# A transformer encoder layer on eight cores: a six-slot ring for gathered rows, a later residual, and attention values with tokens on partitions

## The edit

Three things are changed. (1) Gather n goes to slot n % 6 of the six slots that follow the stream's last position in the ring of nine, in place of n % 9 of all nine; the slots of the last three tiles of the stream are not used by gathers. The first six gathers wait for the stream's tiles in their slots, and every later one for the user of the gather six before it. (2) The residual (two VectorE operations, with the waits for `pg` and `ple`) moves from ahead of the loop over u to behind its 17th dot product. (3) The values `nv` are made with tokens on partitions: the first 128 tokens as two 128 x 512 products, the 32 far ones as four 32 x 256 products in four groups of partitions. The 16 transposes go, the product with the probabilities has tokens on its output partitions, and its result is copied, turned by two transposes and given the bias of the values there.

```diff
+ROWS_RING = 6
...
+        def rows_slot(n, a=0, b=TILE):
+
+            return slot(GATHERS + n % ROWS_RING, a, b)
...
             for n in range(2 * SLOTS):
 
-                if n < RING:
+                if n < ROWS_RING:
                     pool.wait_ge(tile_used, GATHERS + n - RING + 1)
-                elif n < SLOTS + RING:
-                    pool.wait_ge(hidden_done, n - RING + 1)
+                elif n < SLOTS + ROWS_RING:
+                    pool.wait_ge(hidden_done, n - ROWS_RING + 1)
                 else:
-                    pool.wait_ge(rows_used, n - SLOTS - RING + 1)
+                    pool.wait_ge(rows_used, n - SLOTS - ROWS_RING + 1)
...
+                    if m == "nv":
+
+                        for n in range(2):
+                            a = j * (D // 2) + n * FW
+                            mm(bank(n), h_t[:, kk * T:kk * T + P], slot(pos, a, a + FW), kk == 0, last)
+                        for q in range(FOLD):
+                            a = j * (D // 2) + q * FAR_V
+                            ins = mm(bank(2, 0, FAR_V, FAR * q, FAR * (q + 1)), h_t[:, kk * T + P:kk * T + NEAR],
+                                     slot(pos, a, a + FAR_V), kk == 0, last)
+                        continue
...
-            def na_turn_values():
-
-                pe.wait_ge(heavy_act, 3)
-                pe.wait_ge(heavy_dve, 3)
-                for fb in range(KB):
-                    pe.transpose(bank(fb // 4, fb % 4 * P, (fb % 4 + 1) * P), na_vt[:, fb * NEAR:fb * NEAR + P], ident)
-                for fb in range(KB):
-                    ins = pe.transpose(bank(2 + fb // 4, fb % 4 * P, (fb % 4 + 1) * P, 0, FAR),
-                                       na_vt[:, fb * NEAR + P:(fb + 1) * NEAR], ident)
-                ins.then_inc(na_v_turned, 1)
...
+            def na_out_turned():
+                wait_short_taken(pe, "na_out")
+                turn("na_out_t", nq, 2)
...
             first = AT["nv", 7] + 2
-            after[first].append(na_turn_values)
-            after[first + 3].append(na_values)
+            after[first + 2].append(na_values)
+            after[first + 3].append(na_out_turned)
...
                     if m == "pa":
-                        wait_short_taken(pe, "na_out")
+                        wait_short_taken(pe, "na_out_t")
...
-            wait_light_taken(dve, "pg")
-            dve.wait_ge(tile_used, DONE["ple"])
-            line.step(dve.tensor_tensor(rest[:], sig_a[:], bank(LIGHT_BANK["ple"]), ALU.mult))
-            line.step(dve.scalar_tensor_tensor(out=rest[:], in0=h2[:], scalar=ALPHA, in1=rest[:], op0=ALU.mult, op1=ALU.add))
-
-
             wait_short_taken(dve, f"rows{FOLD - 2}")
             wait_short_taken(dve, f"rows{FOLD - 1}")
+
+            def residual():
+
+                wait_light_taken(dve, "pg")
+                dve.wait_ge(tile_used, DONE["ple"])
+                line.step(dve.tensor_tensor(rest[:], sig_a[:], bank(LIGHT_BANK["ple"]), ALU.mult))
+                line.step(dve.scalar_tensor_tensor(out=rest[:], in0=h2[:], scalar=ALPHA, in1=rest[:], op0=ALU.mult,
+                                                   op1=ALU.add))
...
             for g in range(SLOTS):
-                pos = GATHERS + g
-                dve.wait_ge(gathered[pos % RING], 16 * (g // RING + 1))
-                dve.scalar_tensor_tensor(out=slot(pos), in0=slot(pos), scalar=1.0, in1=rows, op0=ALU.mult, op1=ALU.mult,
+                dve.wait_ge(gathered[g % ROWS_RING], 16 * (g // ROWS_RING + 1))
+                dve.scalar_tensor_tensor(out=rows_slot(g), in0=rows_slot(g), scalar=1.0, in1=rows, op0=ALU.mult, op1=ALU.mult,
                                          accum_out=hidden[:, g:g + 1]).then_inc(hidden_done, 1)
                 if g == SLOTS // 2:
+                    residual()
                     expert_weights(0)
             expert_weights(1)
```

More of the change, by code:

```diff
@@ L49 @@
 FAR = NEAR - P
+FAR_V = NA_W // FOLD
 C_NQ, C_NK, C_NV = 0, NA_W, 2 * NA_W
@@ L108 @@
          [f"att_h{n}" for n in range(KC // 4)] +
-         ["norm", "na_s0", "na_s1", "na_p0", "na_p1", "o_t", "na_out", "m_t", "a_sum", "a_var", "h2_t"] +
+         ["norm", "na_s0", "na_s1", "na_p0", "na_p1", "o_t", "na_out", "na_out_t", "m_t", "a_sum", "a_var", "h2_t"] +
          [f"rows{n}" for n in range(FOLD)] +
@@ L210, in encoder_layer @@
         att_h = decay[:, 0:KC * P]
-        na_v = logs[:, 0:2 * NA_W]
+        na_v = logs[:, 0:NA_W + FAR_V]
         na_s = logs[:, 2 * NA_W:2 * NA_W + 4 * NEAR]
-        na_pt = logs[:, 3 * NA_W:3 * NA_W + 8 * P]
-        na_vt = k_t[:, 0:KB * NEAR]
+        na_pt = logs[:, 3 * NA_W:3 * NA_W + 5 * P]
         key_t = xn[:, 0:HP * NKEYS]
@@ L258, in slot @@
             return ring[p0:p1, s + a:s + b]
+        def rows_slot(n, a=0, b=TILE):
+            return slot(GATHERS + n % ROWS_RING, a, b)
         landed = [sem(f"tile_landed_{n}") for n in range(RING)]
-        gathered = [sem(f"rows_gathered_{n}") for n in range(RING)]
+        gathered = [sem(f"rows_gathered_{n}") for n in range(ROWS_RING)]
         x_landed = [sem(f"x_landed_{n}") for n in range(2 * BLOCKS)]
@@ L278, in encoder_layer @@
         gg_sig, a_sig, b_sig, rms_done = (sem(n) for n in ("gla_gate_sig", "sig_a_ready", "sig_b_ready", "rms_done"))
-        na_max, na_exp, na_probs, na_v_turned, na_v_act, na_v_dve = (sem(n) for n in (
-            "na_max", "na_exp", "na_probs", "na_v_turned", "na_v_act", "na_v_dve"))
+        na_max, na_exp, na_probs = sem("na_max"), sem("na_exp"), sem("na_probs")
         gains_done = sem("gains_done")
@@ L367, in _ @@
             for n in range(2 * SLOTS):
-                if n < RING:
+                if n < ROWS_RING:
                     pool.wait_ge(tile_used, GATHERS + n - RING + 1)
-                elif n < SLOTS + RING:
-                    pool.wait_ge(hidden_done, n - RING + 1)
+                elif n < SLOTS + ROWS_RING:
+                    pool.wait_ge(hidden_done, n - ROWS_RING + 1)
                 else:
-                    pool.wait_ge(rows_used, n - SLOTS - RING + 1)
+                    pool.wait_ge(rows_used, n - SLOTS - ROWS_RING + 1)
                 g = n % SLOTS
                 pool.indirect_dma_start(
-                    out=slot(GATHERS + n), out_offset=None, in_=peer_u if n < SLOTS else peer_v,
+                    out=rows_slot(n), out_offset=None, in_=peer_u if n < SLOTS else peer_v,
                     in_offset=bass.IndirectOffsetOnAxis(ap=experts[:, g:g + 1], axis=0),
-                ).then_inc(gathered[(GATHERS + n) % RING], 16)
+                ).then_inc(gathered[n % ROWS_RING], 16)
         @block.tensor
@@ L578, in na_turn @@
             def na_turn(jb):
-                name, keys_n = f"na_p{jb}", P if jb == 0 else FAR
+                name = f"na_p{jb}"
                 pe.wait_ge(na_probs, 1)
                 short_free(pe, name)
+                n = short_bank(name)
                 for g in range(4):
-                    a = g * NEAR + jb * P
-                    ins = pe.transpose(bank(short_bank(name), g * P, (g + 1) * P, 0, keys_n), na_s[:, a:a + keys_n], ident)
-                ins.then_inc(short_done, 1)
-            def na_turn_values():
-                pe.wait_ge(heavy_act, 3)
-                pe.wait_ge(heavy_dve, 3)
-                for fb in range(KB):
-                    pe.transpose(bank(fb // 4, fb % 4 * P, (fb % 4 + 1) * P), na_vt[:, fb * NEAR:fb * NEAR + P], ident)
-                for fb in range(KB):
-                    ins = pe.transpose(bank(2 + fb // 4, fb % 4 * P, (fb % 4 + 1) * P, 0, FAR),
-                                       na_vt[:, fb * NEAR + P:(fb + 1) * NEAR], ident)
-                ins.then_inc(na_v_turned, 1)
+                    a = g * NEAR
+                    if jb == 0:
+                        ins = pe.transpose(bank(n, g * P, (g + 1) * P), na_s[:, a:a + P], ident)
+                        continue
+                    for c in range(FOLD):
+                        r = slice(OWN * c, OWN * (c + 1))
+                        ins = mm(bank(n, g * OWN, (g + 1) * OWN, r.start, r.stop), na_s[r, a + P:a + NEAR], ident[r, r],
+                                 True, True)
+                ins.then_inc(short_done, 1)
             def na_values():
@@ L601, in na_values, with head @@
                 wait_short_taken(pe, "na_p1")
-                pe.wait_ge(na_v_act, 1)
-                pe.wait_ge(na_v_dve, 1)
+                pe.wait_ge(heavy_act, 3)
+                pe.wait_ge(heavy_dve, 3)
                 short_free(pe, "na_out")
                 n = short_bank("na_out")
[L606 to L614, removed]
+                def head(g, c):
+                    return bank(n, g * NA_DIM, (g + 1) * NA_DIM, OWN * c, OWN * (c + 1))
+                for g in range(4):
+                    for c in range(FOLD):
+                        h, p = 4 * c + g, (g % 2 * 2 + g // 2) * P + c * OWN
+                        mm(head(g, c), na_pt[:, p:p + OWN], na_v[:, h * NA_DIM:(h + 1) * NA_DIM], g == 0, False)
```

(27 more changed lines are left out.)

## What the kernel has to compute

```python
# neighbourhood attention: 16 heads of 64, each query sees a window of keys
probs = softmax(scores + bias)            # rows sum to 1
y_na  = einsum(probs, v_win)              # v = h @ w_in[nv] + b_in[nv]
# PEER: 8 heads x 16 experts for each token; u and v are 16384 x 2048
hid = jnp.einsum('td,ted->te', xt, u[et])
w = gt * jax.nn.gelu(hid, approximate=False)
y_c = jnp.einsum('te,ted->td', w, v[et])
ple = (p[i] @ w_ple[i]) * jax.nn.sigmoid(h @ w_ple_gate[i])
h = layer_norm(DEEPNORM_ALPHA * h + y_c + ple, ln_b_g[i], ln_b_b[i])
```

## The kernel as it stood

| | |
|---|---|
| median of 3 runs | 788.62 us (788.01 to 792.58) |
| profiled execution | 786.74 us |
| its span, slowest core | 784.8 us (cores: 779.1 to 784.8) |
| TensorE matmul busy | 522.6 us (67%) |
| VectorE busy | 145.5 us (19%) |
| ScalarE busy | 64.4 us (8%) |
| GpSimd busy | 89.6 us (11%) |
| DMA | 259.73 MB, mean 331 GB/s |

### One profiled run, no edit

One profiled execution on the slowest core, in us unless ns is written; L12 is line 12 of the kernel. 1 busy time (PEld: TensorE's weight loads), 2 busy tenths in 40 slices (PEclk: granted clock), 3 DMA queues, 4 the chain that ended last, 5 costly groups with the idle time before them and its releaser, 6 DMA issues.

```text
span 784.8 us, 6519 instructions; the slowest of 8 cores (779.1 to 784.8 us)
## 1 busy us (share of the span) xinstructions
PE 522.6 (67%) x2874; PEld 241.8 (31%) x2874; DVE 145.5 (19%) x241; ACT 64.4 (8%) x114; POOL 89.6 (11%) x71
## 2 busy tenths in 40 slices
PE   2899999998999687769956667665421000165664
PEld 2445565654777454546501001111000000000000
DVE  3212000003111010001000001006205997600001
ACT  2243111000020020011000001001000000000000
POOL 0000000000000000000000000000114886222310
PEclk9977888888789989979665556656555555555555
DMA  8999998999999999999999999999998999999995
GB/s 258 341 344 343 325 334 266 321 346 347 347 323 340 348 345 336 334 342 348 345 328 338 344 349 339 333 347 349 339 326 301 320 346 345 343 340 329 341 345 206
DMA packets 36555, 259.73 MB, mean 331 GB/s; under 512 B 4240, under 2 KB 4368, under 8 KB 5424
## 3 DMA queue, kind: packets, MB, share of 16 engines
q1 hardware_dynamic: 27056, 190.81, 71.9%
q0 software_dynamic: 9472, 68.52, 25.7%
HBM read 259.05 MB, written 0.26 MB: 330 GB/s over the span
## 4 chain that ended last, share of the span: by engine, by line
DMA 55%; PE 33%; POOL 4%; ACT 3%; DVE 3%; issue 1%; SPq 0%; POOLq 0%; DVEq 0%; ACTq 0%
PE psum L384 32%; DMA weight_ring<-peer_v,expert_index 13%; DMA weight_ring<-w_in 12%; DMA weight_ring<-peer_wq 7%; DMA weight_ring<-w_out 6%; DMA weight_ring<-w_ple 5%; POOL weight_ring L376 4%; DMA weight_ring<-w_ple_gate 3%; DMA weight_ring<-peer_u,expert_index 3%; DMA weight_ring<-w_proj_b 3%; DMA weight_ring<-w_proj_a 2%; DMA x_normed<-x_in 1%; DVE weight_ring L1173 1%; DVE decay_logs L936 1%; DVE decay_logs L941 1%
## 5 line engine op out<-in xcount | busy, mean ns | idle before, releaser
L384 PE MATMUL psum<-h_features,weight_ring 128*128 128x160 f32 (+2 forms) x800 | 161.7, 369 | 13.5 <-DMA weight_ring<-w_in 13.5
L384 PEld LDWEIGHTS psum<-h_features,weight_ring 128*128 128x128 f32 (+1 forms) x800 | 142.6, 215 | 43.5 <-DMA weight_ring<-w_in 16.7
L384 PE MATMUL psum<-weight_ring,expert_weight_sel 128*32 128x512 f32 x256 | 61.0, 1046 | 120.0 <-DVE expert_weight_sel L1166 85.4
L384 PE MATMUL psum<-weight_ring,transposed_a 128*32 128x512 f32 x384 | 75.5, 891 | 46.4 <-DMA weight_ring<-w_ple_gate 29.0
L376 POOL DMA_INDIRECT weight_ring<-peer_u,expert_index x32 | 57.6, 1801 | 356.7 <-PE psum L384 347.1
L384 PE MATMUL psum<-weight_ring,h_features 128*32 128x512 f32 (+1 forms) x640 | 74.4, 589 | 4.0 <-DMA weight_ring<-w_in 4.0
L1173 DVE SCALAR_TENSOR_TENSOR weight_ring<-weight_ring,x_normed 128x2048 f32<-128x2048 f32 x32 | 72.0, 2288 | 9.6 <-DMA weight_ring<-peer_u,expert_index 9.6
L384 PEld LDWEIGHTS psum<-weight_ring,expert_weight_sel 128*32 128x32 f32 x256 | 6.4, 139 | 175.3 <-issue 90.0
L384 PEld LDWEIGHTS psum<-weight_ring,transposed_a 128*32 128x32 f32 x384 | 10.2, 132 | 100.9 <-DMA weight_ring<-w_ple_gate 49.2
L384 PE MATMUL psum<-weight_ring,transposed_b 128*32 128x512 f32 x128 | 29.6, 1023 | 16.2 <-DMA weight_ring<-w_out 15.5
L376 POOL DMA_INDIRECT weight_ring<-peer_v,expert_index x32 | 30.0, 936 | 66.8 <-PE psum L384 50.0
(11 more groups left out here) (169 smaller groups left out, 255.5 us busy)
## 6 DMA issues: line engine op xcount, KB each, us to landing
weight_ring<-w_in SPq DMA_DIRECT2D x104, 1024.0 KB, 20.2
weight_ring<-w_proj_b SPq DMA_DIRECT2D x16, 1024.0 KB, 23.7
weight_ring<-w_out SPq DMA_DIRECT2D x16, 1024.0 KB, 25.6
weight_ring<-peer_wq SPq DMA_DIRECT2D x16, 1024.0 KB, 25.3
weight_ring<-w_ple_gate SPq DMA_DIRECT2D x16, 1024.0 KB, 25.5
weight_ring<-w_proj_a SPq DMA_DIRECT2D x8, 1024.0 KB, 21.3
x_normed<-x_in SPq DMA_DIRECT2D x4, 512.0 KB, 8.0
weight_ring<-w_ple SPq DMA_DIRECT2D x2, 1024.0 KB, 41.6
```

The lines of the kernel that those rows point to most:

```text
L384: return pe.matmul(dst, lhs, rhs, start=start, stop=stop, skip_group_check=True)
```

## On the chip

About level: a run takes 0.32% less time than it did.

Over 36 runs of each kernel the changed one took 784.36 us (782.65 to 789.84) and the one before 787.45 us (784.71 to 792.58). The ratio is 0.9968, with a 95% interval of 0.9956 to 0.9980: about 2.5 us faster. The ratio goes by the averages of the runs (785.09 and 787.60 us); the medians lie 3.1 us apart.

A forecast was written before the change was run, and what follows sets the result against it. The prediction took the kernel to be bound by its transfers, with DMA engines full nearly everywhere. From 788.6 us it took 0 us for the values and 2.15 us for the hole, giving 786.4 us, range 783.5 to 790.0 us.

The forecast's parts named there:

- The values with tokens on partitions give 0 us: Stage of the values: sixteen transposes go and TensorE's work shortens a little, but the same tiles must arrive; 0 us.
- slightly longer chain of copy, transposes and bias: Stage of the values: a ring of nine hides this chain, so it costs nothing.
- The hole near 600 us: Start of the gathers: DMA share 0.66 for 5 us and 0.91 for the next 5 us, 2.15 us of transfer time lost.
- With the residual behind the 17th dot product slots return early, and the hole closes: Start of the gathers: dot products begin when the first rows land, so slots return early; gains 2.15 us.
- Six slots suffice: Gathers: six slots give a cycle of 18 us, against 12.4 us for shortest landing, dot product and issue together.
- the median landing of 24.5 us: Gathers, issue to landing: claimed to be queueing that should shrink with the ring; the shortest is 7.4 us.
- The main risk: Gathers: six slots leave too little queued, 0.1 us for each of 64 gathers, 6.4 us, ending at 792.9 us.
- The residual fits in VectorE's slack: Residual moved among the dot products: it takes under 1.5 us, which VectorE's slack absorbs.

The follow-up runs named there:

- the second timing: The unaltered change, and six slots with late residual and old values, each against the kernel before (799.39 us): both 796.28 us, 0.9951 and 0.9954.
- the first comparison: The whole change against the kernel before, 36 runs each: 784.36 us against 787.45 us, ratio 0.9968.

## Afterwards

### Why the prediction was right, and where one step of it was not

The outcome was 784.36 us where 786.4 us (783.5 to 790.0) had been forecast, and 0.9968 times the kernel before where the forecast came to 0.9972 (786.4 / 788.6). The forecast gained 2.15 us on a starting time of 788.6 us, the median of 3 runs; over 36 runs that start was 787.45 us, which is 1.2 of the 2.0 us between forecast and outcome. The sign, the size and the place of the gain were right; the step that said what closes the hole was not, and two smaller readings were off.

**Main cause.** The kernel is bound by its transfers, 259.73 MB for each core at 331 GB/s before and 332 GB/s after. At the change from the weight stream to the gathered rows the DMA engines ran short of work: from 580 to 620 us they were idle for 3.15 us before (mean of eight cores) and 0.65 us after. That is 2.5 us, and the kernel became 2.5 us faster (3.1 us by the medians). The engines no longer ran short because the seventh, eighth and ninth gathers went out by 583.43 us, where the ninth had gone out at 597.46 us. This takes two edits together, a ring of six slots for the gathers and the residual behind the 17th dot product. Timed once more, where all kernels were slower, the change left 0.50 us idle and gave 0.9951 (0.9933 to 0.9969).

**The values with tokens on partitions give 0 us: right.** That the engines are full in that stage with either form (share 1.00 or 1.01) was the argument. With only this part of the change the kernel took 0.9995 of the time before (0.9976 to 1.0013). With the other two parts and the old values it took 796.28 us, as much as the whole change beside it. So the part is worth 0 us to within about 1.5 us. The prediction had allowed for a slightly longer chain of copy, transposes and bias; the result of the attention came earlier instead. As the mean of eight cores its last write starts at 372.7 us where it was 383.5 us, but it is first used when the tiles of the next projection land, at 398.9 us in both kernels. TensorE's busy time fell from 522.6 to 499.7 us between two cores with different clocks. As the mean of eight cores it fell from 512.2 to 499.6 us, and in the second timing, with only the form of the values changed, from 515.9 to 506.1 us. The time saved turned into waiting for tiles.

**The hole near 600 us is what can be gained: right in place, its size read from one core.** The prediction took 2.15 us from the slowest core between 600 and 610 us. That was right for this core, which from 580 to 620 us has a share of 0.95, or 2.0 us idle. But it was one of the smaller holes: the eight cores lost 1.6 to 6.0 us in the same execution, 3.15 us on average, and 5.40 us on average in a later profile of the kernel with only the new values. Nor did the hole close wholly, as 0.65 us stayed. The two errors go against each other, so it is partly luck that 2.15 us came so near the measured 2.5 us.

**"With the residual behind the 17th dot product slots return early, and the hole closes": this step was wrong as it stood.** It made the late residual the whole cause and asked of the ring of six only that it do no harm. With the late residual and nine slots the hole stayed: 4.60 us idle, against 5.40 us with nine slots and the early residual on the same chip. The kernel took 788.34 us, 0.9987 (0.9969 to 1.0006). The step that was missed is that GpSimd issues its gathers in order, and with nine slots the seventh to the ninth wait for the last three stream tiles, until 595.88 us. Slots returned by VectorE before that can't be used, since the gathers for them stand behind. With six slots only the first six gathers wait for the stream, the sixth goes out at 577.86 us, and the next three follow by 583.43 us into returned slots. The ring of six without the late residual does harm instead: the kernel took 1.0103 of the time before, with 14.45 us idle, because with nine slots nine gathers were out when VectorE began, and with six only six. The Trainium skill's page "DMA: Bandwidth & Descriptors", in "Anatomy of one DMA — SWDGE (gpsimd) path", states that DMA engines do not wait on semaphores, and that any wait happens on the issuing sequencer before dispatch. The issue times of the three kernels agree: a gather whose slot isn't free holds back those behind it. No run kept nine slots and issued the gathers in another order, which would have tested this alone.

**Six slots suffice: right.** The argument was that six transfers in line last longer than one slot needs to come back, and that the median landing of 24.5 us was queueing. The main risk that it named, 0.1 us lost for each of 64 gathers or 6.4 us, did not come: from 660 to 760 us the engines were idle 0.90 us where it had been 0.62 us. With six slots the median landing fell to 16.0 us at a full DMA share, and with four slots to 10.1 us, at 0.9990 of the time before. Were the 16.0 us real latency, four slots would have cost about 115 us, by an estimate of 1.8 us more for each of 64 gathers. Yet four slots left 4.05 us idle where the stream ends: a ring deep enough for the steady pace was too shallow for the changeover.

**The residual fits in VectorE's slack: right.** Its two operations (0.68 and 0.69 us) with the first half's weights (0.17 and 0.69 us) come between two dot products, and from 620 to 660 us the engines are idle 0.20 us, where it was 0.40 us before; in the second profile of the change it was 0.55 us. No hole opens there.

### What to carry to other kernels

Where transfers bound a kernel, look for the stretches in which the DMA share dips on all cores, and there for the instruction that holds the next transfer back; work saved on an engine beside a full share was worth nothing here. When one ring is handed from one stream to another, list for each of the first transfers which engine releases its slot: a queue issued in order is only as early as its latest wait, so a smaller ring that avoids the slots of the last tiles can be faster, provided that its user starts at once. Test such paired edits one at a time: here the late residual with nine slots gave 0.9987 and the ring of six with the early residual 1.0103, where both together gave 0.9968.

### What the runs showed of the hardware that was not expected

- The same kernel before took 787.45, 789.57 and 799.39 us in three comparisons. From 290 to 540 us, with the engines full in all, the cores moved 340.4 and 340.8 GB/s on average in the profiles of the first comparison and 336.1 and 336.2 GB/s in those of the third (mean of eight cores). That is 1.2 to 1.4% less, and the changed kernel took 1.5% longer there (796.28 against 784.36 us). Why the rates differ stays open.
- The issue of a gather on GpSimd takes 0.93 or 0.94 us at its shortest and up to 3.02 us when VectorE is already in a dot product. In the kernel after (core 3), nine issues began while a dot product ran, and they took 1.95 to 3.02 us. Sixteen began first and had a dot product begin during them, and they took 0.93 or 0.94 us; the dot products took 2.29 us in all cases. So in this kernel it counts which of the two began first. The one at 580.27 us took 2.88 us: VectorE had begun a dot product of 2.29 us at 580.05 us, and the issue ended 0.8 us after it. In the kernel before, with dot products back to back, 16 of the 32 gathers of `u` took 1.90 or 1.91 us to issue. The DMA engines stayed full all the same: from 620 to 660 us they were idle 0.40 us, as a transfer takes about 3.0 us (an estimate, 1.05 MB at 345 GB/s). The Trainium skill's page "SBUF — State Buffer", in "Who interferes with whom", states that VectorE with both inputs in SBUF contends with GpSimd's reads; the dot product here has both of its inputs there, and the trace agrees for the issues that begin inside a dot product, but not for the sixteen that began before it.
